# A two-layer hybrid trunk on eight cores: attention with V and ones as the stationary operand, scan buffers placed anew, gates and decays computed within the convolution

### Which function is being tuned?

```python
def _attend(q, k, v):                      # 8 heads, d = 96, value width 64
    s = jnp.einsum('bqhd,bkhd->bhqk', qi, k).astype(jnp.float32) * scale
    pr = jax.nn.softmax(s, axis=-1)
    return jnp.einsum('bhqk,bkhd->bqhd', pr.astype(v.dtype), v)
...
    # in _layer
    o_a = _attend(q, k, v)                   # latent tokens: keys of context and latent
    qkv = jax.nn.silu(_dwconv(qkv_b, p['conv_w']))
    beta = jax.nn.sigmoid(gb)
    g = -jnp.exp(p['a_log']) * jax.nn.softplus(ga + p['dt_bias'])
    o_f, s_f = _gdn_chunk(gq, gk, gv, g[:, :, 0], beta[:, :, 0], s0[:, 0])       # forward scan
    o_bw, s_b = _gdn_chunk(fl(gq), ..., s0[:, 1])                                # backward scan
    o_b = _rms(o_f + fl(o_bw), p['gdn_onorm'])
    o_c = _chunk_mlp(cu, cv, p)
    br = jnp.stack([o_a * jax.nn.silu(z_a), o_b * jax.nn.silu(z_b), o_c * jax.nn.silu(z_c)], axis=2)
    yb = jnp.einsum('btnw,nwd->btnd', br, p['w_branch'])
    y = jnp.sum(jax.nn.sigmoid(gl) * yb, axis=2) @ p['w_o']
    x = x + gate * y
...
    # in _gdn_chunk: gc = cumsum(g) within a chunk, decay = exp(gc_i - gc_j), A = strict(kb k^T * decay),
    # Tinv = (A + I)^-1, then a scan over the chunks with the state S
```

### What was edited?

Attention's PV now takes V as the stationary operand: `vx` holds for each pair of heads V of the first, 64 columns of ones, V of the second, so that a 128-column window gives V and ones in the order that a head needs. The probabilities are the moving operand, 512 columns. The sum over keys then comes out transposed already, with the softmax denominator on the other 64 partitions, so the transposes and the zeroing go; VectorE takes a reciprocal of 64x512, multiplies it by the gate and then by the result. Scores are issued two items ahead, in front of the PV of the current item. The first modulation load goes ahead of the weights of the next stage, and `wgab` is loaded during attention. Gates and decays are projected before the convolution and worked out in steps within it, in buffers of their own at the arena's top. The scan's buffers are placed so that the slots 0 to 2 come free earlier, and the first three loads of the merge are issued before the parts of step 7.

```diff
--- before.py
+++ after.py
@@ -214,23 +214,26 @@
         r = Region(arena, ARENA)
         qT = r.buf([8, 1024], BF16)
         kT = r.buf([8, 1280], BF16)
-        vx = r.buf([10, 8, 65], BF16)
+
+
+        vx = r.buf([40, 3, 64], BF16)
+        vx4 = vx.rearrange("p (n g) s d -> p n g s d", n=10)
         cT = [r.buf([5, 128], BF16) for _ in range(2)]
         cqn = r.buf([384], BF16)
         ckvb = r.buf([256], BF16)
         ckv32 = [r.buf([256]) for _ in range(2)]
         kr32 = [r.buf([32]) for _ in range(2)]
-        ckvc = [r.buf([256]) for _ in range(2)]
+        ckvc = [scr2[:, 512 + i * 256:768 + i * 256] for i in range(2)]
         krc = [r.buf([32]) for _ in range(2)]
         krr = [r.buf([32]) for _ in range(2)]
         krt, kru = r.buf([32]), r.buf([32])
-        rt, ru = r.buf([8, 32]), r.buf([8, 32])
+        rt, ru = scr[:, 768:1024].rearrange("p (h d) -> p h d", h=8), r.buf([8, 32])
         cosq, sinq, cosk, sink = (r.buf([10, 32]) for _ in range(4))
         ggqk = r.buf([64])
         sF = [r.buf([4]) for _ in range(2)]
         sQK = [r.buf([32]) for _ in range(2)]
         krss = r.buf([10])
-        kg32 = r.buf([8, 64])
+        kg32 = wm[:].rearrange("p a b -> p (a b)")[:, 0:1024].bitcast(F32).rearrange("p (h d) -> p h d", h=8)
         sqF = r.buf([384], BF16)
         sqr = r.buf([32], BF16)
         qkf_at = r.at
@@ -240,23 +243,25 @@
         krse = stat[:, 40:50]
         sqq = scr[:, 0:768].rearrange("p (h d) -> p h d", h=8)
         sqk = scr2[:, 0:512].rearrange("p (h d) -> p h d", h=8)
-        opair = r.buf([4, 128], BF16)
-        rden = r.buf([4])
-
-        r = Region(arena, ARENA)
+        rden = scr[:, 0:512]
+
+        TOP = ARENA - 2880
+        r = Region(arena, ARENA, TOP)
+        gab = r.buf([8, 16])
+        gg, bet, gt1, gt2 = (r.buf([8, 8]) for _ in range(4))
+        gcum, ekl, egl, nbet, gt3 = (r.buf([2, 8, 4]) for _ in range(5))
+        ea = r.buf([8])
+        gst = gab[:, :, 0:8]
+
+        r = Region(arena, TOP)
         qTb = r.buf([4, 1024], BF16)
         kTb = r.buf([4, 1024], BF16)
         vtok = r.buf([8, 512], BF16)
         ktok = r.buf([8, 512], BF16)
         at_o = r.at
         oacc = r.buf([8, 512])
-        gab = r.buf([8, 16])
-        gg = r.buf([8, 8])
-        bet = r.buf([8, 8])
-        gcum, ekl, egl, nbet = (r.buf([2, 8, 4]) for _ in range(4))
-        gst = gab[:, :, 0:8]
         after_b = r.at
-        r = Region(arena, ARENA, at_o)
+        r = Region(arena, TOP, at_o)
         xpg = [r.buf([4, 4, 260], BF16) for _ in range(2)]
         dgs = [r.buf([20, 128], BF16) for _ in range(2)]
         q32 = [r.buf([512]) for _ in range(3)]
@@ -275,7 +280,7 @@
 
 
         parts0 = [Region(x, 4096) for x in (scr[:].bitcast(BF16), scr2[:].bitcast(BF16), wm[:].rearrange("p a b -> p (a b)"))]
-        parts0.append(Region(arena, ARENA, after_b))
+        parts0.append(Region(arena, TOP, after_b))
         parts1 = [Region(wring[i][:], 8192) for i in range(4)]
 
         def room(d, dt=F32, late=False):
@@ -285,19 +290,23 @@
             return next(x for x in parts if x.at + need <= x.size).buf([4, 128], dt)
 
         both = lambda *a, **k: [room(d, *a, **k) for d in range(2)]
+        row = Region(rowp[:].bitcast(BF16), 8000)
+        Ebc, Dk = both(), both()
+        qg, kg, attT, Sbb, kp, Rb = ([None] * n for n in (3, 3, 3, 2, 2, 2))
+        for a in (qg, kg, attT):
+            a[2] = both(BF16)
+        N0, N1 = both(), both()
+        Pm = [both() for _ in range(2)]
+        for a in (qg, kg, attT, kp, Rb):
+            a[0] = both(BF16)
+
         Sa, Sc = both(late=True), both(late=True)
-        Sbb = [both(BF16, late=True) for _ in range(2)]
-        xv = both(BF16, late=True)
-        qg, kg, attT = ([both(BF16, late=(i == 1)) for i in range(3)] for _ in range(3))
-        kp, Rb = ([both(BF16, late=(i == 1)) for i in range(2)] for _ in range(2))
-        Ebc, Dk, N0, N1 = both(), both(), both(), both()
-        Pm = [both() for _ in range(2)]
-        obb = [parts0[3].buf([512], BF16)]
-        junk = parts0[3].buf([512], BF16)
-        gt1 = scr[:, 0:64].rearrange("p (a b) -> p a b", a=8)
-        gt2 = scr[:, 64:128].rearrange("p (a b) -> p a b", a=8)
-        gt3 = scr[:, 192:256].rearrange("p (a b c) -> p a b c", a=2, b=8)
-        ea = scr[:, 128:136]
+        xv, Sbb[0], Sbb[1], qg[1], kg[1] = ([room(0, BF16), row.buf([4, 128], BF16)] for _ in range(5))
+        for a in (attT, kp, Rb):
+            a[1] = both(BF16, late=True)
+        obb = [row.buf([512], BF16)]
+        junk = row.buf([512], BF16)
+        assert parts1[3].at <= 8192 and all(p.at <= 8192 for p in parts1)
         BB, CB, OB, AB = psf[0:2], psf[2:4], psf[4], psf[5:7]
 
         r = Region(arena, ARENA)
@@ -346,6 +355,13 @@
         def qk_rows(n):
             return qnb[n % 3] if n < 8 else ktok[:, n - 8, :]
 
+        def v_and_ones(kb, h):
+            return vx[:, kb * 4 + h // 2, h % 2:h % 2 + 2, :].rearrange("p s d -> p (s d)")
+
+        def exps(idx):
+
+            return act_attn
+
         def v4(ps):
             return ps[:].rearrange("p (a b) -> p a b", a=4)
 
@@ -495,7 +511,7 @@
 
                 hp, hf, hl, kb = items[idx]
                 h = hp * 2 + hl
-                ps = bank(SP2, ("S", l, idx), act_attn, ("PT", l, idx))
+                ps = bank(SP2, ("S", l, idx), exps(idx), ("PT", l, idx))
                 for b in range(2):
                     x = pe.matmul(out=ps[:, b * 512:(b + 1) * 512], lhsT=kT[0:100, h, (kb + b) * 128:(kb + b + 1) * 128],
                                   rhs=qT[0:100, h, hf * 512:(hf + 1) * 512], start=True, stop=True)
@@ -506,28 +522,20 @@
                 w.wait_ge(*act_a.at("qT", l, 7))
                 w.wait_ge(*act_a.at("kT", l, 9))
                 a_S(l, 0)
+                a_S(l, 1)
                 for idx, (hp, hf, hl, kb) in enumerate(items):
                     h = hp * 2 + hl
                     if kb == 0:
-                        po = bank(PO, ("po", l, idx), dve_attn, ("opair", l, idx + 4))
-                        pov = po[:, 0:260].rearrange("p (j e) -> p j e", j=4)
-                        w.wait_ge(*dve_attn.at("zero", l, idx))
-                    if idx + 1 < len(items):
-                        a_S(l, idx + 1)
+                        po = bank(PO, ("po", l, idx), dve_attn, ("brA", l, idx + 4))
+                    w.wait_ge(*exps(idx).at("PT", l, idx))
+                    if idx + 2 < len(items):
+                        a_S(l, idx + 2)
                     if l == 0 and idx % 9 == 8 and idx // 9 < 8:
                         mod_half(1, idx // 9)
-                    w.wait_ge(*act_attn.at("PT", l, idx))
                     for b in range(2):
-                        for j in range(4):
-                            x = pe.matmul(out=pov[:, j, :], lhsT=PT[idx % 2][:, b * 512 + j * 128:b * 512 + (j + 1) * 128],
-                                          rhs=vx[:, kb + b, h, :], start=False, stop=(kb + b == 9), skip_group_check=True)
-                    x.then_inc(*pe_attn.up(("PV", l, idx)))
-                    if kb == 8 and hl == 1:
-                        ps = bank(TRB, ("oT", l, idx), dve_attn, ("brA", l, idx))
-                        w.wait_ge(*dve_attn.at("opair", l, idx))
-                        for j in range(4):
-                            x = pe.transpose(out=ps[:, j * 128:(j + 1) * 128], in_=opair[:, j, :], identity=identb[:])
-                        x.then_inc(*pe_attn.up(("oT", l, idx), ("attn_end", l)))
+                        x = pe.matmul(out=po[:], lhsT=v_and_ones(kb + b, h), rhs=PT[idx % 2][:, b * 512:(b + 1) * 512],
+                                      start=(kb + b == 0), stop=(kb + b == 9))
+                    x.then_inc(*pe_attn.up(("PV", l, idx), ("attn_end", l)))
                 w.wait_ge(*dve_mod.at("mch", 1, 7))
 
             def phase_a(l):
@@ -577,6 +585,8 @@
                         x.then_inc(*pe_b.up(("pc", l, t)))
                     if t % 6 == 1 and t < 24:
                         gate(l, 8 + t // 6)
+                    if t == 6:
+                        g_sums(l)
                     if 3 <= t < 19:
                         n = t - 3
                         ps = bank(TRB, ("qkT", l, n), dve_b, ("qkT", l, n))
@@ -621,7 +631,7 @@
                 x.then_inc(*pe_gdn.up(("gab", l)))
 
             def g_sums(l):
-                ps = OB
+                ps = psf[5]
                 w.wait_ge(*dve_gdn.at("gg", l))
                 for d in range(2):
                     pe.matmul(out=ps[:, d * 32:d * 32 + 32], lhsT=masks[:, d, :], rhs=gg[:, :, d * 4:d * 4 + 4], start=True, stop=True)
@@ -635,6 +645,8 @@
                 ps = AB[d]
                 if s_ >= 1:
                     w.wait_ge(*dve_gdn.at("Lk", l, s_ - 1, d))
+                else:
+                    w.wait_ge(*dve_gdn.at("tot", l))
                 for h in range(4):
```

(97 more changed lines are left out.)

### Where does the old version spend its time?

How to read it: one execution, slowest core, us unless ns; L and a number is a source line. 1 busy time by engine, 2 the same in 40 slices (tenths; PEclk the granted TensorE clock), 3 DMA queues, 4 the chain that set the end, 5 groups by cost and what they waited for, 6 DMA issues and landing times.

```text
span 1809.0 us, 31155 instructions; the slowest of 8 cores (1779.0 to 1809.0 us)
## 1 busy us (share of the span) xinstructions
PE 1439.3 (80%) x11348; PEld 969.5 (54%) x11348; DVE 857.9 (47%) x1615; ACT 704.3 (39%) x1314; POOL 447.4 (25%) x504
## 2 busy tenths in 40 slices
PE   0776578996799998677876767799959999968987
PEld 0543234664788887233343433346549988853433
DVE  0366121336566777223452651215556667742445
ACT  3467585442233333211133777735323332322210
POOL 0133000333535443000001330004343535420000
PEclk9998799998899999788998989999969999979999
DMA  9802643610000010654107031053000000052233
GB/s 212 114 20 33 80 55 44 83 25 13 1 3 23 25 24 6 100 70 69 25 1 125 19 65 24 3 81 40 13 12 1 25 1 24 25 87 46 48 65 116
DMA packets 92420, 83.61 MB, mean 46 GB/s; under 512 B 8048, under 2 KB 85872, under 8 KB 92272
## 3 DMA queue, kind: packets, MB, share of 16 engines
q0 software_dynamic: 65728, 58.04, 23.0%
q1 hardware_dynamic: 26544, 23.59, 4.4%
HBM read 128.90 MB, written 10.75 MB: 77 GB/s over the span
## 4 chain that ended last, share of the span: by engine, by line
PE 59%; DVE 12%; DMA 11%; issue 8%; ACT 8%; POOL 2%; DVEq 0%; ACTq 0%; POOLq 0%
PE pp L674 8%; PE pp L679 8%; PE pp L760 7%; DMA wr<-w_in 5%; ACT arena L927 4%; DVE arena L1068 4%; PE pp L418 4%; PE pp L755 3%; DMA wr<-w_mod 3%; PE pp L555 3%; PE pp L770 2%; DVE arena L1076 2%; PE pp L500 2%; PE ps L522 2%; PE ps L760 2%
## 5 line engine op out<-in xcount | busy, mean ns | idle before, releaser
L760 PE MATMUL pp<-hT,wr 128*128 128x512 bf16 x616 | 153.9, 395 | 32.5 <-DMA wr<-w_in 32.5
L927 ACT ACTIVATE arena<-pp 128x1024 bf16<-128x1024 f32 x160 | 156.7, 1022 | 51.0 <-PE pp L500 50.4
L1068 DVE TENSOR_TENSOR arena<-pp,arena 128x512 f32<-128x512 f32 (+2 forms) x141 | 87.1, 627 | 165.5 <-ACT arena L1048 145.3
L1068 DVE TENSOR_TENSOR arena<-twoI,pp 128x512 f32<-128x512 f32 x112 | 76.8, 685 | 144.1 <-PE pp L674 123.2
L1006 ACT COPY arena<-pp 128x512 f32<-128x512 f32 x80 | 46.9, 586 | 223.0 <-PE pp L679 223.0
L760 PEld LDWEIGHTS pp<-hT,wr 128*128 128x128 bf16 x616 | 61.5, 100 | 112.3 <-issue 44.7
L1550 POOL DMA_DIRECT2D wr<-w_in x32 | 28.5, 895 | 374.2 <-PE pp L755 185.0
L679 PE MATMUL pp<-arena 128*128 128x128 f32 x768 | 108.1, 284 | 12.0 <-DVE arena L1068 8.9
L1048 ACT ACTIVATE arena<-pp 128x512 f32<-128x512 f32 x77 | 46.0, 597 | 180.2 <-PE pp L760 176.5
L1068 DVE TENSOR_TENSOR arena<-arena 128x512 bf16<-128x512 f32 (+3 forms) x196 | 104.7, 552 | 18.5 <-POOL arena L1628 8.5
L522 PEld LDWEIGHTS ps<-arena 128*128 128x128 bf16 x1280 | 53.2, 100 | 106.8 <-issue 103.5
(11 more groups left out here) (306 smaller groups left out, 2837.3 us busy)
## 6 DMA issues: line engine op xcount, KB each, us to landing
wr<-w_in POOLq DMA_DIRECT2D x28, 1024.0 KB, 13.5
wm<-w_mod POOLq DMA_DIRECT2D x16, 512.0 KB, 6.1
wr<-w_br POOLq DMA_DIRECT2D x6, 1024.0 KB, 12.2
wr<-w_mod POOLq DMA_DIRECT2D x4, 1024.0 KB, 39.7
x<-xin SPq DMA_DIRECT2D x8, 512.0 KB, 17.2
wr<-w_o POOLq DMA_DIRECT2D x4, 1024.0 KB, 13.2
y<-x SPq DMA_DIRECT2D x8, 512.0 KB, 2.6
nckv<-arena SPq DMA_DIRECT2D x16, 128.0 KB, 1.7
```

The lines of the kernel that those rows point to most:

```text
L760: x = pe.matmul(out=gl[:], lhsT=wgp[:, kc, (oc_ % 4) * 128:(oc_ % 4 + 1) * 128], rhs=hT[:, kc, hf * 512:(hf + 1) * 512], start=(kc == 0), ...
L927: act.activation(out=PT[idx % 2], in_=SP2.tile("S", l, idx)[:], func=AF.Exp, scale=SC).then_inc(*act_attn.up(("PT", l, idx)))
L1068: return dve.tensor_tensor(out=out, in0=in0, in1=in1, op=op)
```

### How long did it take before?

| what | us |
|---|---|
| median of 3 runs (1809.1 to 1850.35) | 1809.43 |
| the profiled execution, its own time | 1810.69 |
| its span (core 5, the slowest; cores 1779.0 to 1809.0) | 1809.0 |
| busy TensorE / VectorE / ScalarE / GpSimd | 1439.3 / 857.9 / 704.3 / 447.4 |
| attention layer 0, table load at 172.7 to last transposes at 287.3 | 114.6 |
| attention layer 1, table load at 1074.0 to last transposes at 1172.7 | 98.7 |
| L927 exponential 128x1024, 160 of them, mean of one | 1.022 |
| TensorE's wait in L388 for wm<-w_mod, once | 15.5 |
| TensorE's wait in L760 for wr<-w_in at the start of the merge, layer 0 / layer 1 | 6.9 / 1.3 |
| stretch 190 to 200: TensorE busy, granted clock | 0.04, 0.50 |
| stretch 331 to 396 (convolution): TensorE busy, ScalarE busy | 60.9, 33.2 |

### Faster or slower?

The edit saved 0.54% of the run time.

The changed kernel takes 1800.53 us, median of 6 runs (from 1797.25), against 1809.54 us before. The ratio is 0.9946, with a 95% interval from 0.9929 to 0.9962: a small gain, clear of noise, where 1770 us was forecast. Each of the two medians includes two executions of six that took over 2% longer, in a slower state of the chip, and the ratio leaves those out. The span of the slowest core is 1796.9 us (it was 1809.0), and the mean of the eight cores' spans fell by 12.0 us.

What follows compares the result with a forecast made beforehand. The prediction took attention to be bound by ScalarE's exponentials. It summed 25 us (attention), 6 us (gates and decays) and 9 us (merge) to 40 us less, so 1770 us, range 1754 to 1789.

Steps and rivals of the forecast that it cites:

- three terms: Savings forecast for the whole kernel: 25 us in attention, 6 us for gates and decays, 9 us at the merge.
- 25 us forecast for attention: Attention in both layers: 12 us less in layer 1, 8 us less in layer 0 from its 18th step, 5 us from load order.
- 6 us forecast for the gates and decays: Between chunk MLP and scan: 7.85 us go in each layer, less costs given back, net 3 us a layer.
- The cycle of attention: Attention's inner cycle: not shortened; an exponential still waits for two score matmuls and the PV, about 0.43 us each.
- The transposes: Ends of attention's groups: the transposes and the waits before them go, putting layer 1 at 12 us less.
- Layer 0: Attention of the first layer: 8 us less from its 18th step on, and 5 us from the first modulation piece going first.
- Gates and decays: Work moved from before the scan: 7.85 us go; 1.9, 0.8, 1.3 and 1 us given back in each layer.
- This last allowance: Convolution: 1 us given back for table loads there, in each layer.
- The merge's loads: Start of the merge: first weights issued earlier cost no wait (6.9 us, 1.3 in layer 1), last store drains sooner: 9 us.
- The long reciprocal: VectorE in attention: 512 numbers cost 3.1 us, with two products some 4.6 us, under a group's 5.3 us, narrowly off the path.
- strongest way to a slower kernel: Attention: reciprocal costs far more per number; at 7.3 us a group VectorE paces, 1815 us; chance of slower 0.03.

### Why was the prediction wrong?

The measured outcome: the change made the kernel 0.5% faster (1809.5 to 1800.5 us), and the forecast was 1770 us, 40 us less. Two of its three terms failed. The main cause of the small outcome: of the 25 us forecast for attention 8.3 came, since the stationary V made TensorE's part of the cycle longer, by 7.2 us a layer, and of the 6 us forecast for the gates and decays none came, since their table loads within the convolution cost 7 us a layer. What gained was the order of the loads: 7.0 us by the modulation piece in layer 0, which is most of the 8.3, and 5.3 us net by the merge's first weights. The gains and losses of the stages, as means over the cores: attention up to its last exponential -8.3, gates and decays with the convolution +1.5, scan +2.5, start of the merge -6.7, the rest of the merge and the output projection -1.2 us.

**The cycle of attention.** The forecast said that the inner cycle is not lengthened, as the scores and the PV take about 0.43 us each in either form. That was a misreading of one row: the mechanism, an exponential that waits for the scores and for the PV of the buffer that it overwrites, was right, and the size of the new PV was wrong. The old PV's 0.41 us in the chain was a piece directly behind a wait, so it held the latency of a single matmul, 193 ns for 65 columns. It hid that the old PV of an item moves 8 x 65 = 520 columns and the new one 2 x 512 = 1024. Behind a wait a pair of 512-column matmuls takes 0.59 us, and a following pair 0.45 us; a single one takes 379 ns. So the chain from one exponential to the next but one grew from 0.41 + 0.45 to 0.59 + 0.45 us, and two exponentials leave every 2.29 us instead of 2.11. That is 0.09 us on each of the 80 items of a layer, 7.2 us, which used up most of what the missing transposes gave: attention of layer 1 went from 96.9 to 94.6 us, not to 85. Two runs show it. With the scores one item ahead, in the old order, but V stationary, layer 1 took 94.7 us and the cycle stayed at 2.29 us: the order has no part in it. With a third buffer for the probabilities, so that no exponential waits for the PV of two items back, layer 1 took 84.1 us and the kernel 1788.0 us. The 379 and 193 ns agree with the Trainium skill, page "TensorE: Matmul & The Clock Gate", section "Single matmul latency", which gives (398 + N)/2.4 ns at full clock.

**The transposes.** The forecast took 12 us out of layer 1 for them and the waits at the ends of the groups, counted to the last transposes. That part held, by an estimate from the stretches: up to the last exponential they gave 2.3 + 7.2 = 9.5 us. Behind it, the stretch to the convolution takes 28.2 us in both layers when the gates and decays are put back, where it was 30.3 and 30.0 us, so about 2 us more a layer left there. The table by stage does not show these 2 us under attention, as the gate projection, now in this stretch, costs 1.7 us (29.9 against 28.2).

**Layer 0.** The forecast was 13 us: 5 from the order of the loads, 8 from attention itself. It got 6.0. The load's part was right, even low: the second modulation piece landed at 202 us where 206 was forecast, TensorE waited 7.2 us where it had waited 15.5, and with the old order of the loads alone put back attention of layer 0 took 112.5 us instead of 105.5. Without this part, attention of layer 0 would have been no shorter than before (111.5 us). The failed term is again the cycle.

**Gates and decays.** The forecast took 7.85 us out before the scan, which came (7.8 to -0.1 us), and 1.3 us for the table load at the scan's start, of which 0.7 us came. It allowed 1.9 us for the projection, which costs 1.7, 0.8 us for the sums, and 1 us for table loads in the convolution, without a reason for that 1 us. This last allowance failed: the convolution went from 80.6 to 89.2 us in layer 0 and from 81.0 to 88.8 us in layer 1. ScalarE is busy for only 33 of 65 us there in the kernel before, but it stands in a chain: its SiLU and square feed VectorE, whose result TensorE transposes three steps later, and the projections behind these transposes in TensorE's program start only after them. Each convolution now has seven table loads of 1.28 us. Three of them, in one burst of 5.3 us, held that chain, and TensorE stood for 3.3 us before one set of transposes. On core 0 it then had the granted clock at 0.52, and eight projection matmuls took 3.62 us; at full clock, on core 1 behind the same wait, they took 1.89. With the six small functions replaced by one that needs no table the convolution took 82.2 us in both layers and the kernel 1784.9 us. With the whole of this work put back between the chunk MLP and the scan the kernel took 1801.4 us, the same as with the change: as made, moving it gained nothing. Even that run kept 2.4 us a layer of loss, since the sums still used a bank that the first decay matmuls need, and TensorE waited for VectorE to read it. By the stages (projection +3.4, convolution +16.4, before the scan -15.8, up to the first inverse +1.4 us), moving this work lost about 5.4 us, an estimate, where 6 us were to be gained. The Trainium skill, page "ScalarE: Activation LUTs", section "What ACT_TABLE_LOAD costs", states 1283 ns for the load, as the trace has it. It adds a drain of about 1380 ns; in the burst of this trace the next function starts within 0.01 us of the load's end and the load within 0.02 us of the function before it, so it does not appear here.

**The merge's loads.** Its first three loads are issued 10 to 20 us earlier, some 4 us of which is the scan that comes earlier. The forecast was 9 us. The start of the merge gained 5.6 us in layer 0 and 1.1 us in layer 1. With these loads put back the two stretches went to 9.3 and 4.5 us, and the kernel took 1806.1 us, 5.5 us more than with the change by the medians (ratios to the kernel before 0.996, 0.9921 to 1.0, and 0.9946, 0.9929 to 0.9962; the two intervals overlap, so the stretches show this gain and the kernel's time alone does not). This mechanism was right, and its size off by a fourth. What the forecast left out: the loads, issued during the scan's last steps, make the scan 1.1 us longer a layer.

**The long reciprocal.** It was put at 3.1 us from two short ones and measures 3.36 us, (3355 - 156)/511 = 6.3 ns for one number more. It stays off the path with the change, where a group of items lasts 5.7 us and VectorE needs 5.06; with the third buffer it is the limit. The forecast also named as its strongest way to a slower kernel that VectorE would need 7.3 us a group, and priced it at 1815 us. That price does not come out: 2 us more on each of 32 groups is 64 us over 1770, some 1834 us. The Trainium skill, page "VectorE: DVE Perf Modes", section "First, the fixed hardware budget", says that the reciprocal is an iterative divide with a repeat count of 8; that it costs far more for one number than a product does, this trace shows (3.36 us against 0.69 us for 64x512).

**Left open.** The last 0.3 us a layer or less by which the scan is longer than before, with the loads put back, lies within the spread between cores. The slowest core gained by its median 9 us where the mean of the cores' spans fell 12.0; which cores are slow changes from run to run, and this was not followed. Nor was it followed why the clock stayed up behind the 3.3 us wait in one convolution of sixteen.

### What carries over to other kernels?

Count the moving columns before and after when operands are swapped: a chain piece directly behind a wait holds one matmul's latency as well, and is no measure of throughput. Where two engines take turns through a ring of two buffers, ask which release closes the cycle; issuing ahead on one side brings nothing while the other side's buffer sets the pace. Work moved into a stage where an engine is half idle is free only if the chain through that engine has slack as long as the burst, table loads included. When work is moved, look also at the buffers that move with it: here a shared bank added a wait of 2.4 us that the new place hid and the old place shows.

### What did the hardware show that was not expected?

A VectorE reciprocal of 64x512 fp32 numbers takes 3.36 us, five times a product of that size (0.69 us).

A wait of 3.3 us by TensorE in a stage at full clock mostly cost more than its length. On core 0, in layer 0, the granted clock was 0.52 and 0.63 in the two stretches of 4 us from 338 us on, the first of which begins within the wait. Of the 10.6 us by which the convolution grew there (80.6 to 91.2 us), 1.6 us is the moved work without its tables (82.2 us), 4.4 us more come with the tables at a clock of 1.00 throughout (86.6 us on core 1), and the last 4.6 us went with the lower clock. In fifteen of sixteen convolutions the clock fell behind this wait, and on core 1 in layer 0 it did not.
